# Modulation rows as plain float32 products in column quarters, and both first norms behind one function set

**Trace summary.** The page is one execution under the profiler, slowest core; times in us unless marked ns, Lnnn a source line. Parts: engine busy times, 40 slices in busy tenths (PEclk is TensorE's granted clock), DMA queues, the critical chain, the costliest instruction groups (busy, mean ns, idle before and its releaser), DMA issues.

```text
span 4918.9 us, 56960 instructions
## 1 busy us (share of the span) xinstructions
PE 4669.9 (95%) x23084; PEld 3699.5 (75%) x23084; DVE 2581.9 (52%) x4439; ACT 1881.7 (38%) x2808; POOL 190.5 (4%) x354
## 2 busy tenths in 40 slices
PE   7999888999998899999999999998999999989999
PEld 4877666778877778888888788566788888766887
DVE  5555545445898856664444543443443443357442
ACT  5656444332336632322222432353432322256331
POOL 0000000000000011210000000000000000000000
PEclk8999998999999999999999999998999999989999
DMA  4222223323436765653443333211233333311332
GB/s 154 65 66 89 66 79 110 115 84 111 135 122 178 204 208 186 189 161 119 121 124 111 91 98 91 69 59 51 85 99 92 97 99 91 129 41 31 99 93 84
DMA packets 269653, 528.19 MB, mean 107 GB/s; under 512 B 149116, under 2 KB 149380, under 8 KB 268752
## 3 DMA queue, kind: packets, MB, share of 16 engines
q1 hardware_dynamic: 109584, 390.22, 25.5%
q0 software_dynamic: 28320, 97.63, 6.1%
q10 hardware_dynamic: 131488, 36.70, 2.9%
HBM read 465.96 MB, written 58.52 MB: 107 GB/s over the span
## 4 chain that ended last, share of the span: by engine, by line
PE 87%; DVE 7%; ACT 3%; issue 2%; DMA 1%; DVEq 0%; SPq 0%; POOL 0%; ACTq 0%; POOLq 0%
PE bank L206 26%; PE bank L207 26%; PE bank L208 26%; PE bank L1342 1%; PE bank L1897 1%; PE bank L1925 1%; DVE arena L2003 1%; DVE arena L1567 1%; PE bank L1802 1%; PE bank L1909 1%; DVE r L192 1%; PE bank L780 1%; DMA gates_dram<-arena 1%; DVE arena L1051 1%; DMA arena<-in_ada_w_dram 0%
## 5 line engine op out<-in xcount | busy, mean ns | idle before, releaser
L206 PE MATMUL bank<-r,r 128*128 128x512 f32 (+2 forms) x5792 | 2276.9, 393 | 40.4 <-DVE r L283 8.8
L207 PE MATMUL bank<-r,r 128*128 128x512 f32 (+2 forms) x5792 | 2254.6, 389 | 0.0
L208 PE MATMUL bank<-r,r 128*128 128x512 f32 (+2 forms) x5792 | 2254.2, 389 | 0.0
L192 DVE TENSOR_TENSOR r<-arena,r 128x1024 fp32r<-128x1024 f32 (+2 forms) x751 | 902.8, 1207 | 1002.9 <-ACT r L182 1002.3
L206 PEld LDWEIGHTS bank<-r,r 128*128 128x128 f32 x5792 | 1098.3, 190 | 295.1 <-issue 53.4
L207 PEld LDWEIGHTS bank<-r,r 128*128 128x128 f32 x5792 | 1098.5, 190 | 234.8 <-issue 6.0
L208 PEld LDWEIGHTS bank<-r,r 128*128 128x128 f32 x5792 | 1097.4, 189 | 234.7
L182 ACT ACTIVATE r<-arena 128x1024 fp32r<-128x1024 f32 (+2 forms) x751 | 776.7, 1041 | 1246.1 <-PE bank L208 1212.3
L1583 DVE SCALAR_TENSOR_TENSOR arena<-bank,arena 128x512 f32<-128x512 f32 x256 | 188.4, 748 | 171.4 <-PE bank L208 171.4
L1759 DVE TENSOR_TENSOR arena<-arena,bank 128x512 f32<-128x512 f32 x88 | 60.6, 689 | 214.9 <-PE bank L208 209.0
L1435 ACT ACTIVATE r<-arena 128x512 fp32r<-128x512 f32 x128 | 81.0, 633 | 237.5 <-DVE arena L1617 237.5
(11 more groups left out here) (326 smaller groups left out, 3209.0 us busy)
## 6 DMA issues: line engine op xcount, KB each, us to landing
arena<-in_pu_dram SPq DMA_DIRECT2D x128, 512.0 KB, 3.7
arena<-in_pv_dram SPq DMA_DIRECT2D x128, 512.0 KB, 3.7
arena<-in_wf_dram SPq DMA_DIRECT2D x64, 512.0 KB, 3.7
gates_dram<-arena ACTq DMA_DIRECT2D x8, 4096.0 KB, 24.3
arena<-gates_dram POOLq DMA_DIRECT2D x128, 256.0 KB, 3.0
arena<-in_ada_w_dram SPq DMA_DIRECT2D x48, 512.0 KB, 4.5
arena<-in_f1g_dram SPq DMA_DIRECT2D x44, 512.0 KB, 3.6
arena<-in_f1u_dram SPq DMA_DIRECT2D x44, 512.0 KB, 3.6
```

What stands on the lines that cost most here:

```text
L192: dve.e.tensor_tensor(lo[:, 0:w], raws[n % NRAW][:, 0:w], hi[:, 0:w].bitcast(F32), ALU.subtract).then_inc(s_lo, 1)
L206: pe.e.matmul(o, l[0], r[0], start=start, stop=False)
L207: pe.e.matmul(o, l[0], r[1], start=False, stop=False)
L208: return pe.e.matmul(o, l[1], r[0], start=False, stop=stop)
```

**Timings so far.**

| what | before |
|---|---|
| median of 3 runs | 4920.78 us (4917.53 to 4923.93) |
| profiled execution's own time | 4920.69 us |
| its span | 4918.9 us |
| TensorE busy | 4669.9 us, 95% of the span |
| VectorE busy | 2581.9 us, 52% |
| ScalarE busy | 1881.7 us, 38% |
| first modulation product of TensorE | starts at 20.40 us |
| first projection of the mixer | starts at 70.73 us |

**Computes.**

```python
silu_c = jax.nn.silu(c)
silu_cc = jax.nn.silu(c_ctx)[None]
mod = jnp.split((silu_c @ ada_w[l] + ada_b[l])[:, None, :], N_MOD, axis=-1)
mod_c = jnp.split((silu_cc @ ada_w[l] + ada_b[l])[:, None, :], N_MOD, axis=-1)
t_ctx = mixer_inputs(modulate(rmsnorm(xc, norm_mix_g[l]), mod_c[0], mod_c[1]), ...)
t_lat = mixer_inputs(modulate(rmsnorm(x, norm_mix_g[l]), mod[0], mod[1]), ...)
x = x + mod[2] * mixer_output(t_lat, context_states(t_ctx), ...)
x = x + mod[5] * peer(modulate(rmsnorm(x, norm_ffn_g[l]), mod[3], mod[4]), *peer_w)
```

**Patch.** Four things are changed together. The pieces of the modulation rows are marked as plain: they are neither cast nor subtracted, TensorE multiplies the raw buffer in float32, and a raw buffer that held such a piece is loaded again once TensorE has used it. A row is 8 float32 products (before 16 of the split kind); that of the k-th block writes 32 rows of the bank at 32 * (k % 4), and the turn adds the four quarters with a summing matrix of 128 rows. The sum of squares of x comes in the third row's place in the order (before: the second), that of the context after the last turn (before: in front of it). One set of functions is loaded for logarithm and exponential of both norms.

```diff
         def sp_weights(sp):
             for n, src in enumerate(stream):
-                sp.wait_ge(s_lo, n - NRAW + 1)
+                if n >= NRAW:
+                    if plain[n - NRAW]:
+                        sp.wait_ge(s_used, n - NRAW + 1)
+                    else:
+                        sp.wait_ge(s_lo, split_before(n - NRAW) + 1)
                 sp.e.dma_start(raws[n % NRAW][:, 0:src.shape[1]], src).then_inc(s_raw[n % NRAW], 16)
 
         def act_high(act, times=1):
             for _ in range(times):
                 n = n_hi[0]
                 n_hi[0] += 1
-                if n < len(stream):
+                if n < len(stream) and not plain[n]:
...
         def pe_weight(pe):
             n = n_pe[0]
             n_pe[0] += 1
-            pe.wait_ge(s_lo, n + 1)
-            return pairs[n % NPAIR]
+            if plain[n]:
+                pe.wait_ge(s_raw[n % NRAW], 16 * (n // NRAW + 1))
+                return raws[n % NRAW]
+            p = split_before(n)
+            pe.wait_ge(s_lo, p + 1)
+            return pairs[p % NPAIR]
...
         def pe_mod_row(pe, b, bank):
+
+
             for q4 in range(4):
-                hi, lo = pe_weight(pe)
-                for k in (2 * q4, 2 * q4 + 1):
-                    c = slice(512 * (k % 2), 512 * (k % 2) + 512)
-                    if k == 0:
-                        pe.e.matmul(bank[0:4, :], sil4[:, k, :], hi[:, c], start=True, stop=False)
-                    t = pe.e.matmul(bank[0:2, :], sil4[:, k, 0:2], lo[:, c], start=False, stop=False)
-                    if k:
-                        t = pe.e.matmul(bank[0:4, :], sil4[:, k, :], hi[:, c], start=False, stop=k == KT - 1)
+                w = pe_weight(pe)
+                for j in range(2):
+                    k = 2 * q4 + j
+                    g = 32 * (k % 4)
+                    t = pe.e.matmul(bank[g:g + 32, :], silc[:, 2 * k:2 * k + 32], w[:, 512 * j:512 * j + 512], start=k < 4,
+                                    stop=k > 3)
                 t.then_inc(s_used, 1)
...
-                t = pe.e.matmul(bank[:, 2 * n:2 * n + 2], mrow[0:4, 128 * n:128 * n + 128], comb[0:4, :], start=True,
+                t = pe.e.matmul(bank[:, 2 * n:2 * n + 2], mrow[:, 128 * n:128 * n + 128], comb, start=True,
                                 stop=True)
...
-                if b % 2:
-                    pe_first_sum(pe, b // 2)
+                if b == 2:
+                    pe_first_sum(pe, 0)
             pe.wait_ge(s_modt, 3)
             pe_mod_turn(pe, 3, banks[4])
+            pe_first_sum(pe, 1)
             pe_table(pe, 3)
             pe_table(pe, 4)
...
-                if b % 2:
-                    act_first_rms(act, b // 2)
+                if b == 2:
+                    act_log_exp(act)
+                    act_first_rms(act, 0)
+            act_first_rms(act, 1)
```

More of the change, by code:

```diff
@@ L154, in gains @@
             return [col(name, at + k) for k in range(KT)]
-        stream = []
+        stream, plain = [], []
         s_raw = [sem(f"raw{i}") for i in range(NRAW)]
@@ L162, in build, with weights, split_before @@
         n_hi, n_lo, n_pe = [0], [0], [0]
-        def weights(srcs):
+        def weights(srcs, as_is=False):
             stream.extend(srcs)
+            plain.extend(as_is for _ in srcs)
             return len(stream)
+        def split_before(n):
+            return n - sum(plain[0:n])
         def sp_weights(sp):
             for n, src in enumerate(stream):
-                sp.wait_ge(s_lo, n - NRAW + 1)
+                if n >= NRAW:
[3 more added lines that the diff above has]
+                        sp.wait_ge(s_lo, split_before(n - NRAW) + 1)
                 sp.e.dma_start(raws[n % NRAW][:, 0:src.shape[1]], src).then_inc(s_raw[n % NRAW], 16)
@@ L177, in act_high @@
                 n_hi[0] += 1
-                if n < len(stream):
-                    w = stream[n].shape[1]
+                if n < len(stream) and not plain[n]:
+                    w, p = stream[n].shape[1], split_before(n)
                     act.wait_ge(s_raw[n % NRAW], 16 * (n // NRAW + 1))
-                    act.wait_ge(s_used, n - NPAIR + 1)
-                    act.e.activation(pairs[n % NPAIR][0][:, 0:w], raws[n % NRAW][:, 0:w], ACTF.Copy).then_inc(s_hi, 1)
+                    if p >= NPAIR:
+                        act.wait_ge(s_used, max(j for j in range(n) if split_before(j + 1) == p - NPAIR + 1 and not plain[j]) + 1)
+                    act.e.activation(pairs[p % NPAIR][0][:, 0:w], raws[n % NRAW][:, 0:w], ACTF.Copy).then_inc(s_hi, 1)
         def dve_low(dve, times=1):
@@ L187, in dve_low @@
                 n_lo[0] += 1
[L188 to L191, removed]
+                if n < len(stream) and not plain[n]:
+                    w, p = stream[n].shape[1], split_before(n)
+                    hi, lo = pairs[p % NPAIR]
+                    dve.wait_ge(s_hi, p + 1)
                     dve.e.tensor_tensor(lo[:, 0:w], raws[n % NRAW][:, 0:w], hi[:, 0:w].bitcast(F32),
@@ L324, in build @@
         hcl = list(zip(*hcR))
-        silc = alloc(16)
-        sil4 = alloc_r(32).rearrange("p (k j) -> p k j", j=4)
-        sil3 = silc.rearrange("p (k j) -> p k j", j=2)
+        silc = alloc(2 * KT + 30)
         comb = alloc(2)
@@ L351, in build @@
         last_chunk = [max(j for j, c in enumerate(chunks) if c[0] == i) + 1 for i in range(5)]
-        mod_used = {b: weights([I["ada_w"][b, q4] for q4 in range(4)]) for b in range(4)}
+        mod_used = {b: weights([I["ada_w"][b, q4] for q4 in range(4)], True) for b in range(4)}
         def pe_mod_row(pe, b, bank):
             for q4 in range(4):
-                hi, lo = pe_weight(pe)
-                for k in (2 * q4, 2 * q4 + 1):
-                    c = slice(512 * (k % 2), 512 * (k % 2) + 512)
-                    if k == 0:
-                        pe.e.matmul(bank[0:4, :], sil4[:, k, :], hi[:, c], start=True, stop=False)
-                    t = pe.e.matmul(bank[0:2, :], sil4[:, k, 0:2], lo[:, c], start=False, stop=False)
-                    if k:
-                        t = pe.e.matmul(bank[0:4, :], sil4[:, k, :], hi[:, c], start=False, stop=k == KT - 1)
+                w = pe_weight(pe)
[4 more added lines that the diff above has]
+                                    stop=k > 3)
                 t.then_inc(s_used, 1)
@@ L375, in act_mod_row @@
             act.wait_ge(s_rowT, b)
-            act.e.activation(mrow[0:4, :], bank[0:4, :], ACTF.Copy).then_inc(s_row, 1)
+            act.e.activation(mrow, bank, ACTF.Copy).then_inc(s_row, 1)
         def dve_mod_add(dve, b, bank):
@@ L441, in pe_first @@
             pe.wait_ge(s_cst, 32)
-            pe.wait_ge(s_sil, 3)
+            pe.wait_ge(s_sil, 1)
             pe.wait_ge(s_set, 1)
@@ L477, in act_first @@
             act.wait_ge(s_cst, 32)
-            act.e.activation(silc, col("c", 0, 16), ACTF.Silu).then_inc(s_sil, 1)
-            act.wait_ge(s_sil, 1)
-            act.e.activation(sil4[:, :, 0:2], sil3, ACTF.Copy).then_inc(s_sil, 1)
+            act.e.activation(silc[:, 0:2 * KT], col("c", 0, 16), ACTF.Silu).then_inc(s_sil, 1)
             act.wait_ge(s_lb, 3)
@@ L506, in dve_first @@
         def dve_first(dve):
+            dve.e.memset(silc[:, 2 * KT:], 0.0)
             dve.e.memset(eps, EPS)
@@ L510, in dve_first @@
             dve.wait_ge(s_cst, 32)
-            dve.e.tensor_tensor(comb[0:4, :], ident[0:4, 0:2], ident[0:4, 2:4], ALU.add)
+            dve.e.tensor_reduce(comb, ident.rearrange("p (g q) -> p q g", g=4)[:, 0:2, :], AX, ALU.add)
             dve.e.tensor_tensor(fg1, col("fin_g", 0, 8), col("n1", 0, 8), ALU.mult)
@@ L522, in dve_first @@
             dve.e.tensor_tensor(e1, l1, lb, ALU.subtract).then_inc(s_lb, 1)
-            dve.wait_ge(s_sil, 2)
-            dve.e.tensor_tensor(sil4[:, :, 2:4], sil3, sil4[:, :, 0:2].bitcast(F32), ALU.subtract).then_inc(s_sil, 1)
             for v in scm + [sc2]:
@@ L665, in build @@
                 in_ring(("mr", j), s_row, j + 1)
-                mod_used[j] = weights([I["ada_w"][j, q4] for q4 in range(4)])
+                mod_used[j] = weights([I["ada_w"][j, q4] for q4 in range(4)], True)
             if j + 1 < 8:
```

**Predicted.** No engine full in the first stage, where TensorE waits for VectorE and a chain sets the end; TensorE nearly full in the mixer. Some 8 us sooner and some -3 us, called about -12 us: 4909 us, range 4894 to 4924 us.

**Effect.** Run time stayed within half a per cent, down by 0.22%.

The changed kernel takes 4911.29 us (median of 18 runs, 4902.38 to 4917.39), the kernel before 4921.19 us (median of 18 runs on the same chip). The ratio is 0.9978 with a 95% interval of 0.9972 to 0.9985, so about 10 us are gained.

What follows compares the result with a forecast made beforehand.

Steps and rivals of the forecast that it cites:

- the forecast's 8 and 3 us: Gains summed to about -12 us: first stage's fourth row ending some 8 us sooner, mixer net some -3 us.
- The main cause: First stage: 48 casts and 48 subtractions go, and with them the modulation rows' wait for them.
- The size of the first stage's gain: First stage: the fourth row should end some 8 us sooner, and the chain behind it moves with it.
- the chain behind the fourth row: End of first stage, turn to scaling, 58.60 to 69.10 us: 10.5 us, not touched by the change.
- the 21.1 us: First stage: TensorE's waiting in all before rows' first products, put down to VectorE's subtraction, 1.2 us each.
- slack behind the turn: First stage: the context's sum and the saved function loads have slack there; no size given.
- The row's time: 8 products of 512 columns should take 2.2 us (four at a time) to 4.4 us (two), against 3.7 us before.
- the strongest way to the slower side: Quarters run one after another, stalls behind rows occur eight times: 4958 us; slower was given 0.08.
- The mixer: Eight rows save 0.5 us each plus 7.4 us of waiting, less some 3 us behind three rows: net some -3 us.
- 7.4 us for the waiting inside the rows: Mixer: waiting of the rows that the change saves, besides 0.5 us for each of eight rows.
- The wait behind the rows of heads 4 to 6: Mixer: next weight needs load, cast, subtraction, 4.5 + 1.0 + 1.2 us, about half hidden: some 3 us behind each row.
- only these three rows would be followed by a stall: Mixer: the stall of some 3 us was counted only behind the three rows that a projection follows.

**Why the prediction was mostly right, and where its terms were off.**

The forecast was 12 us faster, 4909 us, and 9.9 us faster was measured, 4911.29 us. The direction and the place were right. That the total came so close is partly luck: the first stage gained more than forecast and the mixer nothing, and the forecast's 8 and 3 us make 11, not 12.

- **The main cause** was named: in the first stage the modulation rows no longer wait for ScalarE's cast and VectorE's subtraction but go at the pace of their loads. With the change in the first stage alone the kernel took 4912.05 us (ratio 0.9983, 0.9974 to 0.9993); with the mixer's rows alone it took 4918.28 us (0.9995, 0.9986 to 1.0005), not to be told from before. With all rows plain but the sums and function loads as before it took 4910.9 us (0.9981), with only the sums and function loads changed 4922.72 us (1.0002).
- **The size of the first stage's gain** was put at 8 us; 11.3 us were measured (the first projection starts at 59.47 us instead of 70.73 us). The step that failed is that the chain behind the fourth row would move with it, untouched. The turn behind the fourth row starts 16 us sooner, 42.49 instead of about 58.6 us, but the chain from there to the first scaling grew from 10.5 to 15.35 us. ScalarE, which works through its list without a gap from 39.31 to 49.3 us, comes later to the copy of the third table, and the load of the last one-hot table took 6.16 us instead of 4.68 us. One reading was wrong too: of the 21.1 us that TensorE stood ahead of the rows' first products, 20.40 us lie ahead of the very first row, mostly for its first piece, whose cast began at 17.94 us, when it had landed. The change leaves that load, and the first row starts only 3.25 us sooner (17.15 instead of 20.40 us).
- **The order of the sums and the one function set** were given no price but slack behind the turn. Alone they bring 0.3 us (first projection at 70.44 us), within the scatter of some 1.5 us, and beside the plain rows 3.1 us (59.47 instead of 62.61 us), which the times don't show (4911.29 and 4910.9 us). A plain piece holds its raw buffer until TensorE has used it, so what stands ahead of the third row delays the loads of the fourth: with the sum of x there, the turn behind the fourth row starts at 47.23 instead of 42.49 us. The slack was not there: function load, logarithm, exponential and the context's squares stand in ScalarE's gapless stretch.
- **The row's time** was bounded by 2.2 to 4.4 us; 1.85 us were measured. Four quarters do overlap: with all eight products in one group of 32 rows a row took 6.99 us, 3.8 times as long, and the kernel 4931.98 us, 20.7 us more than the changed kernel. So the strongest way to the slower side, that the quarters run one behind another, was a real risk; its 4958 us had been put too high by counting stalls that a long row hides (1.02 us were left behind one). The Trainium skill, TensorE: Matmul & The Clock Gate, section "Why this matters for your kernels", says that products whose outputs lie in different blocks of 32 partitions run at the same time, with a factor of 2.38 for three of them; this case's trace agrees, with 3.8 for four.
- **The mixer** was put at 3 us less; it takes 759.2 us instead of 758.1 us, so nothing came of rows that are 2.1 us shorter. The sum took 7.4 us for the waiting inside the rows, which is that of six of the eight rows; all eight waited 15.8 us. The wait behind the rows of heads 4 to 6 was the right mechanism and too small: 5.3 us each instead of 3 us, since the row is shorter than reckoned and hides little of the load (3.69 us), cast (1.06 us) and subtraction (1.24 us). Even so these rows with their waits are shorter, 7.1 to 7.3 us instead of 9.0 to 9.6 us.
- **Where the mixer's savings went:** the step that failed is that only these three rows would be followed by a stall. Behind the rows of heads 9 and 10 VectorE's order puts the next head's decays behind the subtraction of a weight whose load had waited for the row's buffer (that load took 6.03 us behind row 9); the decays start 10.3 and 8.5 us after the row's start instead of 6.4 us, and TensorE waits for what hangs on them. From row 4 to row 9 the mixer gained 5.4 us, from row 9 to row 11 it lost 6.7 us. The kernel with the mixer's rows alone changed and the one with the old order show it too (3.9 and 5.7 us gained, 7.2 and 7.1 us lost); the two with rows of the split kind in the mixer do not (141.7 us from row 9 to row 11, before 141.8 us). This is read from traces; no run takes that delay away by itself. With rows 4 to 6 moved behind the next head's backward gate the wait behind them did not go away: ScalarE, with three casts of later weights ahead of the row's copy in its order, held up the turn for 14.3 us in all. The mixer then took 754.5 us, but the time, 4908.9 us, can't be told from the changed kernel's.

**What to carry to other kernels.**

Taking a conversion out of a stream also takes out a buffer: pieces that are used as they come hold the load buffer until the slowest engine is done with them, and the next converted piece then starts its whole way, load, cast and subtraction, behind them. In the first stage here, which then waited for loads alone, the gain stayed (11.3 us); in the mixer, where other work of each engine stands behind the conversions in its order, their later start gave the gain back. Thin products in plain float32 paid here only with their parts in separate groups of columns: in one group the kernel was slower than before (ratio 1.0019). And each engine's own order should be read for what stands behind the delayed work, or ahead of the short work, when another engine gets faster.

**What the hardware showed beyond that.**

Eight float32 products of 512 columns take 6.99 us in one group of 32 rows, 0.87 us each, and 1.85 us in four groups, both at a granted clock of 1.00, although all four groups lie in one bank and read all 128 partitions. A product of the split kind takes 0.23 us at the same clock, so a plain one in a single group costs 3.8 times as much. The Trainium skill, FP8 and Floating Point Precision, section "TensorE Precision Notes", says that true float32 is four passes through the array; the trace comes close, with 0.87 against 0.23 us.
